# Two more expert weight chunks loaded early in each layer, and gather, modulation and products taken block by block

**Trace summary.** One profiled execution on the slowest core, in us unless ns is written; L12 is line 12 of the kernel. 1 busy time (PEld: TensorE's weight loads), 2 busy tenths in 40 slices (PEclk: granted clock), 3 DMA queues, 4 the chain that ended last, 5 costly groups with the idle time before them and its releaser, 6 DMA issues. The chain is left out here.

```text
span 2205.3 us, 27395 instructions
## 1 busy us (share of the span) xinstructions
PE 1752.0 (79%) x11832; PEld 1031.0 (47%) x11832; DVE 566.0 (26%) x1127; ACT 356.8 (16%) x725; POOL 58.9 (3%) x89
## 2 busy tenths in 40 slices
PE   6897765656658977655556579999999999999999
PEld 4454111211117842211111147777578677785785
DVE  1434000100006640100000034242353243414432
ACT  2231000000000010000000012223431121423310
POOL 0000000000000000000000001020000001100000
PEclk9997887878779978878887889999999999999999
DMA  9982899999999937999999953211412242113320
GB/s 405 386 360 86 376 429 428 428 428 428 428 428 426 389 124 318 429 428 429 428 429 422 428 241 133 91 59 63 181 69 105 110 153 78 72 63 115 115 96 38
DMA packets 43502, 586.77 MB, mean 266 GB/s; under 512 B 4912, under 2 KB 5040, under 8 KB 8080
## 3 DMA queue, kind: packets, MB, share of 16 engines
q1 hardware_dynamic: 40464, 574.18, 63.0%
q0 software_dynamic: 2224, 8.48, 1.0%
q10 hardware_dynamic: 720, 2.74, 0.3%
HBM read 584.33 MB, written 1.05 MB: 265 GB/s over the span
## 5 line engine op out<-in xcount | busy, mean ns | idle before, releaser
L1328 PE MATMUL ps<-ring,arena 128*32 128x512 f32 x1536 | 246.1, 773 | 176.7 <-DMA ring<-in_experts 164.2
L1328 PE MATMUL ps<-arena 128*32 128x512 f32 x1536 | 250.2, 788 | 155.6 <-DMA arena<-in_experts 155.6
L1094 PE MATMUL ps<-arena,ring 128*128 128x256 f32 (+3 forms) x1248 | 238.2, 353 | 9.2 <-DVE arena L1910 2.6
L1094 PEld LDWEIGHTS ps<-arena,ring 128*128 128x128 f32 (+2 forms) x1248 | 207.3, 192 | 38.5 <-ACT arena L687 6.1
L1328 PEld LDWEIGHTS ps<-ring,arena 128*32 128x32 f32 x1536 | 48.8, 126 | 357.8 <-DMA ring<-in_experts 224.8
L1328 PEld LDWEIGHTS ps<-arena 128*32 128x32 f32 x1536 | 50.0, 128 | 352.9 <-DMA arena<-in_experts 259.2
L1424 PE MATMUL ps<-arena,ring 128*128 128x256 f32 x768 | 188.0, 390 | 0.7 <-issue 0.7
L1424 PEld LDWEIGHTS ps<-arena,ring 128*128 128x128 f32 x768 | 140.7, 191 | 30.2 <-issue 10.6
L1447 PE MATMUL ps<-arena,ring 128*128 128x256 f32 x640 | 150.5, 385 | 0.0
L2139 DVE TENSOR_TENSOR arena<-ps,arena 128x512 f32<-128x512 f32 x16 | 10.3, 686 | 497.7 <-PE ps L1328 497.7
L1447 PEld LDWEIGHTS ps<-arena,ring 128*128 128x128 f32 x640 | 120.5, 192 | 30.8 <-issue 15.4
(11 more groups left out here) (343 smaller groups left out, 1887.9 us busy)
## 6 DMA issues: line engine op xcount, KB each, us to landing
ring<-in_experts SPq DMA_DIRECT2D x96, 2048.0 KB, 35.7
arena<-in_experts SPq DMA_DIRECT2D x96, 2048.0 KB, 35.7
ring<-in_stream SPq DMA_DIRECT2D x61, 2048.0 KB, 8.2
arena<-in_stream SPq DMA_DIRECT2D x15, 2048.0 KB, 21.3
ring<-in_stream SPq DMA_DIRECT2D x2, 1728.0 KB, 7.2
gate<-in_b_mod POOLq DMA_DIRECT2D x4, 512.0 KB, 10.2
ring<-in_stream SPq DMA_DIRECT2D x4, 512.0 KB, 3.5
tab<-in_tables_first SPq DMA_DIRECT2D x1, 1729.0 KB, 42.8
```

The source lines that it names most:

```text
L1094: mm = M(dst, lhs(k), rhs(k), start=k == 0, stop=k == n - 1)
L1328: mm = M(bank(b + half)[32 * e:32 * e + 32], x[:, k, 32 * e:32 * e + 32], wk[:, e, half * HALF:(half + 1) * HALF], start=k == 0, stop=k == ...
```

**Old kernel.**

| | us |
|---|---|
| median of 3 runs (2209.26 to 2212.17) | 2212.15 |
| the profiled execution's own time | 2207.09 |
| its span | 2205.3 |
| TensorE matmul busy (79% of the span) | 1752.0 |
| TensorE weight load busy (47%, beside the matmuls) | 1031.0 |
| VectorE busy (26%) | 566.0 |
| ScalarE busy (16%) | 356.8 |

**Reference program.**

```python
def _expert_choice_ffn(u, w_router, w_g, w_u, w_d):      # u = h * (1 + scale) + shift
    b, n, _ = u.shape                                    # n = 256, 16 experts
    cap = CAPACITY_FACTOR * n // N_EXPERTS               # 32 tokens for each expert
    logits = jnp.einsum('bnd,de->ben', u, w_router, preferred_element_type=jnp.float32)
    aff = jax.nn.softmax(logits, axis=1)
    gate, idx = lax.top_k(aff, cap)
    bidx = jnp.arange(b)[:, None, None]
    xe = u[bidx, idx]
    hg = jnp.einsum('becd,edf->becf', xe, w_g)
    hu = jnp.einsum('becd,edf->becf', xe, w_u)
    ye = jnp.einsum('becf,efd->becd', jax.nn.silu(hg) * hu, w_d) * gate[..., None].astype(u.dtype)
    return jnp.zeros_like(u).at[bidx, idx].add(ye)
```

**Change tried.** Chunks 8 and 9 of each layer get places of their own outside the ring: chunk 8 goes in two halves into the table of norm parameters (`ln`) and the first part of the first block's tables (`tab2`), as soon as the post-norm has written the hidden state; chunk 9 goes into the buffers of the accumulator and the later expert products in the arena, as soon as the logits are out. The ring's place numbers count the other 94 chunks. TensorE gathers two blocks, and then takes the gate products of a block as soon as that block is modulated, followed by the gather of the block two further on; even blocks are modulated by VectorE, odd ones by ScalarE. The loop over the four groups on TensorE and the one over the chunks on SyncE are written out instead of being loops of the engines, and the load of the second norm's parameters waits until chunk 8 is used.

```diff
+HALVED, WHOLE = WIDE, WIDE + 1
...
+        elif key[0] == "expert" and key[2] in (WIDE, WIDE + 1):
+            place.append(HALVED if key[2] == WIDE else WHOLE)
         elif n < narrowed:
-            place.append(wide[(n - widened) % WIDE])
+            place.append(wide[rounds % WIDE])
+            rounds += 1
...
+            if s == WHOLE:
+                return arena[:, 2048:2048 + cols]
...
+        def halves_of(n):
+            return (ln_t[:, 0:2 * D], tab2[:, 0:2 * D])
...
-                    with sp.Fori(0, NG) as g:
-                        for m in range(3 * KD):
-                            i = n + m
-                            sp.wait_ge(used, g * (3 * KD) + (i - WIDE + 1))
-                            sp.dma_start(room(i, EG * D), w["experts"][layer][bass.ds(g, 1), m].rearrange("a p c -> p (a c)")
-                                         ).then_inc(landed[place[i]], 16)
...
+                if key[0] == "expert":
+                    _, layer, s = key
+                    src = w["experts"][layer][s // (3 * KD), s % (3 * KD)]
+                    if place[n] == HALVED:
+                        sp.wait_ge(*S("post_dve").at("h", layer, 0, 1))
+                        for i, part in enumerate(halves_of(n)):
+                            sp.dma_start(part, src[:, i * 2 * D:(i + 1) * 2 * D]).then_inc(landed[HALVED], 16)
+                    else:
+                        if place[n] == WHOLE:
+                            sp.wait_ge(*S("ffn_pe").at("logits", layer))
+                        sp.dma_start(room(n, EG * D), src).then_inc(landed[place[n]], 16)
...
-                    act.wait_ge(*Spx.turn(g, "gather", 0))
-                    for k in range(KD // 2):
-                        A(ff["xg"][:, k], bank(6)[:, k * P:(k + 1) * P], ACT.Identity, scale=modcol[:, l, 3, k, 0:1],
+                    for k in range(1, KD, 2):
+                        act.wait_ge(*Spx.turn(g, "gather", k))
+                        A(ff["xg"][:, k], bank(6)[:, k // 2 * P:k // 2 * P + P], ACT.Identity, scale=modcol[:, l, 3, k, 0:1],
...
-                with pe.Fori(0, NG) as g:
-
+                for g in range(NG):
+                    up = Sx.again if g else Sx.up
                     pe.wait_ge(*Spl.turn(g, "pick"))
+                    def gather(k):
+                        for a in range(TT):
+                            mm = M(bank(7 - k % 2)[:, k // 2 * P:k // 2 * P + P], h[:, a, k * P:(k + 1) * P], ff["pick_g"][:, a],
+                                   start=a == 0, stop=a == 1)
+                        mm.then_inc(*up("gather", k))
+                    gather(0)
+                    gather(1)
                     for k in range(KD):
-                        for a in range(TT):
-                            mm = M(bank(6 + k // 4)[:, k % 4 * P:k % 4 * P + P], h[:, a, k * P:(k + 1) * P], ff["pick_g"][:, a],
-                                   start=a == 0, stop=a == 1)
-                        if k % 4 == 3:
-                            mm.then_inc(*Sx.up("gather", k // 4))
-                    pe.wait_ge(*Sax.turn(g, "xg", 3))
-                    pe.wait_ge(*Svx.turn(g, "xg", 7))
-                    for m in range(2):
-                        for k in range(KD):
-                            mm = products(2 * m, ff["xg"], k, streamed(g, m, k))
-                            mm.then_inc(used, 1)
+                        pe.wait_ge(*(Sax if k % 2 else Svx).turn(g, "xg", k))
+                        products(0, ff["xg"], k, streamed(g, 0, k)).then_inc(used, 1)
+                        if k + 2 < KD:
+                            gather(k + 2)
+                    for k in range(KD):
+                        products(2, ff["xg"], k, streamed(g, 1, k)).then_inc(used, 1)
...
-            ln_params(0, 1, S("post_dve").at("h", 0, 0, 1))
+            ln_params(0, 1, consumed(("expert", 0, WIDE)))
```

More of the change, by code:

```diff
@@ L308, in two_block_program @@
     place, arrived, occupant, latest = [], [], [], {}
-    early = len(EARLY)
+    early, rounds = len(EARLY), 0
     wide = [s for s in range(WIDE) if s not in EARLY] + [EARLY[(widened + i) % early] for i in range(early)]
@@ L321, in two_block_program @@
         occupant.append(before)
-        arrived.append((arrived[before] if before is not None else 0) + 16)
+        arrived.append((arrived[before] if before is not None else 0) + (32 if place[n] == HALVED else 16))
         latest[place[n]] = n
@@ L389, in S @@
             return signals[name]
-        landed = [ctx.enter_context(nc.semaphore(f"weights_landed{s}")) for s in range(WIDE)]
+        landed = [ctx.enter_context(nc.semaphore(f"weights_landed{s}")) for s in range(WIDE + 2)]
         used = ctx.enter_context(nc.semaphore("weights_used"))
@@ L631, in _ @@
                 key, shape = order[n]
-                if key[0] == "expert":
-                    layer = key[1]
-                    with sp.Fori(0, NG) as g:
-                        for m in range(3 * KD):
-                            i = n + m
-                            sp.wait_ge(used, g * (3 * KD) + (i - WIDE + 1))
-                            sp.dma_start(room(i, EG * D), w["experts"][layer][bass.ds(g, 1), m].rearrange("a p c -> p (a c)")
-                                         ).then_inc(landed[place[i]], 16)
-                    n += 3 * KD * NG
-                    continue
                 if occupant[n] is not None:
@@ L647, in _ @@
                     sp.wait_ge(*S("norm_dve").at("out", ("first", 2)))
+                if key[0] == "expert":
[9 more added lines that the diff above has]
+                        sp.dma_start(room(n, EG * D), src).then_inc(landed[place[n]], 16)
+                    n += 1
+                    continue
                 c = shape[0] * shape[1]
@@ L1320, in streamed @@
                 def streamed(g, m, k):
-                    i = base + m * KD + k
-                    pe.wait_ge(landed[place[i]], g * (16 * 3 * KD // WIDE) + arrived[i])
-                    return room(i, EG * D).rearrange("p (e f) -> p e f", e=EG)
+                    i = base + (3 * g + m) * KD + k
+                    pe.wait_ge(landed[place[i]], arrived[i])
+                    parts_of = halves_of(i) if place[i] == HALVED else (room(i, EG * D)[:, 0:2 * D], room(i, EG * D)[:, 2 * D:])
+                    return lambda e, f: parts_of[e // 2][:, e % 2 * D + f * HALF:e % 2 * D + (f + 1) * HALF]
                 def products(b, x, k, wk):
@@ L1328, in products @@
                             mm = M(bank(b + half)[32 * e:32 * e + 32], x[:, k, 32 * e:32 * e + 32],
-                                   wk[:, e, half * HALF:(half + 1) * HALF], start=k == 0, stop=k == KD - 1,
+                                   wk(e, half), start=k == 0, stop=k == KD - 1,
                                    tile_position=(0, 32 * e))
@@ L1354, in ffn @@
                                                      T1("ident"))
-                        mm.then_inc(*Sx.up("turned", b))
+                        mm.then_inc(*up("turned", b))
                     for k in range(KD):
@@ L1366, in ffn @@
                             M(bank(2 * a + half), ff["put_g"][:, a * P:(a + 1) * P], ff["ye"][:, half * HALF:(half + 1) * HALF],
-                              start=True, stop=True).then_inc(*Sx.up("y", a, half))
+                              start=True, stop=True).then_inc(*up("y", a, half))
                 Sx.close_loop(NG)
@@ L2128, in ffn @@
                     up = Sx.again if g else Sx.up
-                    ve.wait_ge(*Spx.turn(g, "gather", 1))
-                    for k in range(KD // 2, KD):
-                        V.tensor_scalar(ff["xg"][:, k], bank(7)[:, k % 4 * P:k % 4 * P + P], modcol[:, l, 3, k, 0:1],
+                    for k in range(0, KD, 2):
+                        ve.wait_ge(*Spx.turn(g, "gather", k))
+                        V.tensor_scalar(ff["xg"][:, k], bank(7)[:, k // 2 * P:k // 2 * P + P], modcol[:, l, 3, k, 0:1],
                                         modcol[:, l, 2, k, 0:1], ALU.mult, ALU.add).then_inc(*up("xg", k))
@@ L2598, in _ @@
             ffn(1)
-            ln_params(1, 1, S("post_dve").at("h", 1, 0, 1))
+            ln_params(1, 1, consumed(("expert", 1, WIDE)))
             second(0)
```

**Estimate beforehand.** The prediction took the weight stream to bound the expert stages: 9.8 us from two early chunks and 5.4 us from an earlier first product, about 15 us per layer, 30 over two; 2212 minus 30 is 2182 us, range 2175 to 2192.

**After the run.** New time over old: 0.986, so faster.

| | before | after |
|---|---|---|
| median, us | 2211.32 (2209.26 to 2212.17, 4 runs) | 2178.88 (2176.28 to 2185.79, 4 runs) |
| the profiled execution's own time, us | 2207.09 | 2180.95 |
| its span, us | 2205.3 | 2179.0 |

The ratio is 0.986 with a 95% interval of 0.9834 to 0.9885: of 2211.32 us that is 31.0 us less (25.4 to 36.7); the two medians are 32.4 us apart. The forecast was 2182 us, 30 us less.

A forecast was written before the change was run, and what follows sets the result against it.

The forecast's parts named there:

- The stream sets the expert stage, and a chunk taken out of it is worth 4.90 us, 9.8 us per layer: Expert stage of each layer: the weight stream sets the time; two chunks loaded early save 9.8 us per layer.
- Both new places open early enough: Idle 28 us ahead of each expert stage: post-norm and logits are out well before the gather, starting at 215.85.
- The block order starts the first product 5.4 us earlier, and the ring with it: Head of the expert stage: first product near 217.9 instead of 223.38, say 5.4 us earlier per layer.
- the low clock: First expert product: gain a little under 5.4 us if its clock is still low; granted clock there was 0.60.
- Groups two to four gain nothing from the order: Later groups of the expert stage: new order gains nothing, since the stream, not TensorE, sets their pace.
- The written-out loops might slow the stream: Saturated expert stream: written-out loops and the split chunk might disturb it, the strongest way to a slower time.
- the counter-case: Expert stream: 86 remaining chunks per layer take 5% longer, 42 us against the gain, 2224 us; slower had chance 0.03.
- What follows shifts as a whole: Work after each expert stage waits for its result and should shift as a whole; no further gain claimed.

**Why the prediction was right, and where steps of it were off.**

The change made the kernel 31.0 us faster (a ratio of 0.986, interval 0.9834 to 0.9885) where 30 was forecast; its median of 2178.88 us lies in the forecast range of 2175 to 2192. The main cause is that in each layer two of the 88 weight chunks that went through the ring behind the first product are now loaded in a stretch of 28 us in which the DMA engines had stood idle. With these early chunks alone the kernel took 2190.84 us beside 2210.32 for the kernel before, by the ratio 18.3 us (14.4 to 22.1) less. The rest came from the new order at the head of a stage (gather, modulation and products block by block): with it alone the kernel took 2198.38 us, 11.7 us (7.5 to 15.9) less. The two ratios, 0.9917 and 0.9947, multiply to 0.9864.

- *The stream sets the expert stage, and a chunk taken out of it is worth 4.90 us, 9.8 us per layer.* This held. From the restart of the ring to the last product 88 chunks took 438.9 us in layer 0, 87 took 434.2 and 86 took 429.1 to 429.3, with the loops written out in all of them; in layer 1 they took 443.5 to 443.6, 438.3, and 433.5 to 433.6. Each chunk is worth 4.7 to 5.1 us there. One early chunk per layer gave 2188.47 us, half way between none (2198.38) and two (2178.88). Inside the stage the DMA engines move 428 GB/s before the change and 427 after it. The Trainium skill ("DMA: Bandwidth & Descriptors", section Bandwidth) puts the ceiling of the 16 SBUF ports at 435.2 GB/s; the trace agrees, staying below it at 427 to 428 over a stage.
- *Both new places open early enough.* This held: in layer 0 chunk 8 was issued at 197.2 and chunk 9 at 205.2 us, and the ring restarted at 225.2.
- *The block order starts the first product 5.4 us earlier, and the ring with it.* This is the term that was mis-sized. The product does start 5.5 us sooner after the gather's start (2.01 us instead of 7.53). But it takes 3.64 us instead of 1.92, because it is granted a clock of 0.50 (1.2 GHz), where it had 1.00 (2.4 GHz) behind a whole gather. In layer 0 of the changed kernel the clock was 0.50 all the way from the hidden state to the gather, 22.35 us in which TensorE worked for 12.23. Over six profiles and two layers the ring restarts 4.1 us sooner, not 5.4. The prediction named the low clock, but left 5.4 in its sum. The Trainium skill ("TensorE: Matmul & The Clock Gate", Part 1) has a clock of two states, throttled until activity releases it; the trace agrees, with 0.50 for the first product behind 2.08 us of gather and 1.00 behind 6.46 us.
- *Groups two to four gain nothing from the order.* This held: at the same number of chunks the stream is as long in either order, within 0.14 us.
- *The written-out loops might slow the stream.* The sum held nothing for this, and the counter-case 5%. With only the loops written out the streams took 438.9 and 443.6 us where they had taken 437.5 and 441.8: 1.5 and 1.8 us longer, 0.4%. The instruction queue moves 0.32 MB more, which at 428 GB/s is at most 0.75 us of those 3.3; the rest is not explained. In the whole time it does not show: that kernel took 2208.1 us, a ratio of 0.9991 (0.9979 to 1.0004).
- *What follows shifts as a whole.* This did not hold throughout. The stretch between the two expert stages did shift (142.01 and 141.98 us). The second block was 5.4 us shorter in the changed kernel's profile, which the forecast did not have. Over the six profiles it took 913.3 to 921.2 us, and the longer ones show a lower granted clock in some stretches of it (0.97 or 0.98 in stretches of 100 us where others have 1.00). The three profiles with the block order are the three shortest, 913.3 to 915.9 against 919.3 to 921.2. Whether the order moves the clock of later work, or that is chance in six executions, was not tried.

That 30 came so close to 31.0 is thus in part luck. From the traces, two chunks and the restart give 2 x (9.8 + 4.1) = 27.8 us, less 3.3 for the loops is 24.5; the measured 31.0 us has an interval of 25.4 to 36.7. The missing 6.5 us is of the size of what the second block varies by (913.3 to 921.2 us), and where it came from stays open.

**What to carry to other kernels.**

When a full stream sets a stage and the DMA engines idle ahead of it, look for memory that is dead in just that stretch: a chunk that finds room there takes about one landing interval off the stage (4.7 to 5.1 us here, with landings 4.90 us apart), and the place need not belong to the ring. Work at the head of such a stage counts as far as it delays the restart of the stream, so shorten the path to the first release of a place; the heads of the later groups, which the stream covers, gave nothing here (0.14 us at most). When heavy TensorE work is moved forward to follow light work, price it at the clock it will be granted there, not at the clock that it had behind a long burst.

**What the runs showed of the hardware.**

- In layer 0 the first expert product took 3.64 us at a granted clock of 0.50 and 1.92 us at 1.00, so that 1.7 of the 5.5 us won by starting it sooner went back to the clock.
- Writing out two engine loops raised the instruction queue from 73 to 93 packets (1.20 to 1.52 MB) and the two saturated streams of about 440 us were longer by 1.5 and 1.8 us, 3.3 us together, where the additional 0.32 MB alone would take 0.75 us at 428 GB/s; this rests on one profile with the engine loops.
- The second block, whose code no edit touched, took 913 to 921 us in six profiles, longer where stretches of it show a lower granted clock (0.97 or 0.98 instead of 1.00); a change of a few us in one pair of profiles can come from there.
